# The first layer norm of blocks 1 to 3 of a fp32 encoder trunk, moved from VectorE to ScalarE and GpSimd

**Profile.** The page is one execution under the profiler, slowest core; times in us unless marked ns, Lnnn a source line. Parts: engine busy times, 40 slices in busy tenths (PEclk is TensorE's granted clock), DMA queues, the critical chain, the costliest instruction groups (busy, mean ns, idle before and its releaser), DMA issues.

```text
span 1710.7 us, 18981 instructions
## 1 busy us (share of the span) xinstructions
PE 1668.1 (98%) x7400; PEld 1377.1 (80%) x7400; DVE 977.3 (57%) x1055; ACT 581.5 (34%) x790; POOL 607.9 (36%) x413
## 2 busy tenths in 40 slices
PE   7999998999899999999989999999999999999998
PEld 5888886888788888888868888888888888888786
DVE  6648686696663443445655554444455443569666
ACT  5222333244333333333433333333333332432220
POOL 0000015102444564664447666656532000342002
PEclk9999999999999999999999999999999999999999
DMA  8533646736254564655556545554549444554542
GB/s 318 200 123 114 243 153 223 287 113 244 97 167 143 191 203 154 197 194 169 177 192 186 183 135 155 165 173 147 194 125 333 152 143 157 189 196 168 195 156 91
DMA packets 181929, 305.66 MB, mean 179 GB/s; under 512 B 7376, under 2 KB 131408, under 8 KB 172112
## 3 DMA queue, kind: packets, MB, share of 16 engines
q1 hardware_dynamic: 176464, 289.77, 50.6%
q0 software_dynamic: 2176, 8.39, 1.3%
q10 hardware_dynamic: 3200, 6.29, 1.0%
HBM read 216.86 MB, written 87.56 MB: 178 GB/s over the span
## 4 chain that ended last, share of the span: by engine, by line
PE 82%; DVE 6%; DMA 6%; POOL 3%; issue 1%; ACT 1%; SPq 1%; POOLq 0%; ACTq 0%
PE acc L977 41%; PE acc L1006 15%; PE acc L823 8%; PE turn L977 7%; PE acc L839 5%; PE turn L1006 5%; DMA raw<-fold_dram 1%; POOL ss_mix L673 1%; DMA wr<-w_gu 1%; DMA hf_dram<-ss_mix 1%; POOL rstd L787 1%; DVE split L1306 1%; DMA af_dram<-g 1%; DVE fa L1439 1%; DVE dw L1517 1%
## 5 line engine op out<-in xcount | busy, mean ns | idle before, releaser
L977 PE MATMUL acc<-fa,wf 128*128 128x512 f32 x1584 | 368.8, 392 | 5.7 <-DVE acc L1543 5.7
L977 PE MATMUL acc<-fb,wf 128*128 128x512 f32 x1584 | 364.7, 391 | 7.2 <-DVE g L1573 7.2
L977 PEld LDWEIGHTS acc<-fb,wf 128*128 128x128 f32 x1584 | 298.5, 189 | 69.6 <-issue 7.6
L977 PEld LDWEIGHTS acc<-fa,wf 128*128 128x128 f32 x1584 | 297.8, 189 | 67.8 <-DVE wf L1446 6.1
L1006 PE MATMUL acc<-dw,da 128*128 128x512 f32 x1386 | 316.5, 390 | 2.0 <-DVE dw L1517 1.9
L1006 PEld LDWEIGHTS acc<-dw,da 128*128 128x128 f32 x1386 | 259.9, 188 | 57.5 <-DVE dw L1517 3.9
L1446 DVE TENSOR_TENSOR wf<-wt,wf 128x512 fp32r<-128x512 f32 x132 | 128.4, 973 | 181.3 <-ACT wf L1139 181.1
L1446 DVE TENSOR_TENSOR wf<-wr,wf 128x512 fp32r<-128x512 f32 x176 | 172.9, 990 | 88.8 <-ACT wf L1139 88.4
L1139 ACT CAST wf<-wr 128x512 fp32r<-128x512 f32 x176 | 108.5, 618 | 230.7 <-PE acc L977 220.3
L673 POOL TENSOR_TENSOR wt<-wr,wt 128x512 f32<-128x512 f32 x88 | 126.5, 1438 | 148.9 <-DVE wf L1446 148.7
L839 PE MATMUL acc<-split,act_sb 128*128 128x512 f32 x768 | 177.4, 392 | 1.3 <-DVE split L1306 1.3
(11 more groups left out here) (106 smaller groups left out, 1639.6 us busy)
## 6 DMA issues: line engine op xcount, KB each, us to landing
wr<-w_gu SPq DMA_DIRECT2D x44, 1024.0 KB, 5.0
dar<-af_dram SPq DMA_DIRECT2D x56, 704.0 KB, 4.3
af_dram<-g SPq DMA_DIRECT2D x33, 512.0 KB, 4.0
raw<-w_in SPq DMA_DIRECT2D x16, 1024.0 KB, 5.0
raw<-fold_dram SPq DMA_DIRECT2D x16, 1024.0 KB, 5.7
fs<-hf_dram SPq DMA_DIRECT2D x14, 1024.0 KB, 7.3
dt_raw<-w_down SPq DMA_DIRECT2D x22, 512.0 KB, 5.7
wt_dram<-dt_t SPq DMA_DIRECT2D x22, 512.0 KB, 4.9
```

What stands on the lines that cost most here:

```text
L977: mm = nc.tensor.matmul(dst, wf[:, slot, a, k, :], fa[half][i][:, v, :, k, :], start=i < 2 and k == 0 and n3 == 0, stop=k == KC - 1 and n3 ...
```

**Starting point.**

| what | value |
|---|---|
| median of three runs | 1711.28 us |
| the profiled execution's own time | 1712.51 us |
| its span in the profile | 1710.7 us |
| PE (TensorE matmul) busy | 1668.1 us, 98% |
| DVE (VectorE) busy | 977.3 us, 57% |
| ACT (ScalarE) busy | 581.5 us, 34% |
| POOL (GpSimd) busy | 607.9 us, 36% |
| chain that ended last: PE, DVE, DMA, POOL | 82%, 6%, 6%, 3% |
| mean granted TensorE clock | 0.993 of full speed |

**Reference program.**

```python
def layer_norm(x, g, b):
    mu = jnp.mean(xf, axis=-1, keepdims=True)
    var = jnp.mean(jnp.square(xf - mu), axis=-1, keepdims=True)
    return (xf - mu) * lax.rsqrt(var + LN_EPS) * g + b

m = pool_mixer(h, a_w_in[j], a_w_group[j], a_scale[j], a_w_out[j])
h = layer_norm(ALPHA * h + m, ln_mix_g[i], ln_mix_b[i])
h = layer_norm(ALPHA * h + swiglu_ffn(h, ffn_w_gu[i], ffn_w_down[i]), ln_ffn_g[i], ln_ffn_b[i])
```

**Patch.** After VectorE has the mean and variance of a block and GpSimd the reciprocal root, GpSimd also forms `shift = 0 - mean * rstd`. ScalarE then computes `rstd * z + shift` of each row tile, and GpSimd multiplies the tile by g and adds b, each in an instruction of 128 x 1024. VectorE no longer applies this layer norm for the first three blocks; it still does so for the last one. GpSimd's instructions for row tiles 2 and 3 of block 1 stand between its `pair_sums`.

```diff
--- before.py
+++ after.py
@@ -138,6 +138,9 @@
         var_eps = sb("var_eps", [P, 2 * MT])
         rstd = sb("rstd", [P, 2 * MT])
         minus_half = sb("minus_half", [P, TT])
+        zeros = sb("zeros", [P, TT])
+        mean_rstd = sb("mean_rstd", [P, TT])
+        shift = sb("shift", [P, TT])
 
         acc = ctx.enter_context(nc.psum_tensor("acc", [P, 6, TOK], F32))
         turn = ctx.enter_context(nc.psum_tensor("turn", [P, 2, TOK], F32))
@@ -204,6 +207,11 @@
         var_ready = sem("var_ready")
         rstd_ready = sem("rstd_ready")
         centered = sem("centered")
+        zeros_ready = sem("zeros_ready")
+        mean_scaled = sem("mean_scaled")
+        shift_ready = sem("shift_ready")
+        normed = sem("normed")
+        gained = sem("gained")
         ln_applied = sem("ln_applied")
 
         tf_made = sem("tf_made")
@@ -676,6 +684,18 @@
                 pool.wait_ge(var_ready, s + 1)
                 nc.gpsimd.tensor_tensor(rstd[:, 0:TT], var_eps[:, 0:TT], minus_half[:], ALU.pow).then_inc(rstd_ready, 1)
 
+            def shift_of(s):
+                pool.wait_ge(rstd_ready, s + 1)
+                nc.gpsimd.tensor_tensor(mean_rstd[:], mv[:, 0:TT, 0], rstd[:, 0:TT], ALU.mult).then_inc(mean_scaled, 1)
+                pool.wait_ge(mean_scaled, s + 1)
+                sub(shift[:], zeros[:], mean_rstd[:]).then_inc(shift_ready, 1)
+
+            def apply(s, j):
+                pool.wait_ge(normed, s * TT + j + 1)
+                nc.gpsimd.tensor_tensor(z[:, j, :], z[:, j, :], gb[:, 0, :], ALU.mult).then_inc(gained, 1)
+                pool.wait_ge(gained, s * TT + j + 1)
+                nc.gpsimd.tensor_tensor(z[:, j, :], z[:, j, :], gb[:, 1, :], ALU.add).then_inc(ln_applied, 1)
+
             def tform(step):
                 pool.wait_ge(tf_landed, 16 * (step + 1))
                 if step:
@@ -748,11 +768,26 @@
                                     pattern=[[-1, P]], channel_multiplier=1).then_inc(ident_ready, 1)
             nc.gpsimd.memset(minus_half[:], -0.5).then_inc(half_ready, 1)
             pool.wait_ge(half_ready, 1)
+            nc.gpsimd.memset(zeros[:], 0.0).then_inc(zeros_ready, 1)
+            pool.wait_ge(zeros_ready, 1)
             rstd_of(0)
+            shift_of(0)
+            for j in range(TT):
+                apply(0, j)
             rstd_of(1)
-            for pi in range(TT):
-                pair_sums(pi)
+            shift_of(1)
+            apply(1, 0)
+            apply(1, 1)
+            pair_sums(0)
+            apply(1, 2)
+            pair_sums(1)
+            apply(1, 3)
+            pair_sums(2)
+            pair_sums(3)
             rstd_of(2)
+            shift_of(2)
+            for j in range(TT):
+                apply(2, j)
             unit_t123(0)
             unit_t4(0)
             unit_t123(1)
@@ -1139,6 +1174,12 @@
                 nc.scalar.copy(wf[:, (NP * n + i) % 8, 0].rearrange("p k n -> p (k n)"), w_source(n, i)
                                ).then_inc(wf_hi, 1)
 
+            def norm(s, j):
+                if j == 0:
+                    act.wait_ge(shift_ready, s + 1)
+                nc.scalar.activation(z[:, j, :], z[:, j, :], ACT.Identity, bias=shift[:, j:j + 1],
+                                     scale=rstd[:, j:j + 1]).then_inc(normed, 1)
+
             def mixer_block(b):
                 for i in range(PAIRS):
                     if i >= 1:
@@ -1155,6 +1196,9 @@
                     if b == 2 and i >= 1:
                         take_turn(i - 1, 0)
                         take_turn(i - 1, 1)
+                    if b:
+                        for j in ((0, 1), (2,), (3,), ())[i]:
+                            norm(b - 1, j)
                     if b == LAST and i >= 2:
                         form_hi(i - 2)
                 for i in range(PAIRS):
@@ -1369,6 +1413,8 @@
                 dve.wait_ge(stats_done, s * ADDS + ADDS)
 
             def aggregate(s):
+                if s:
+                    dve.wait_ge(normed, s * TT)
                 for j in range(TT):
                     nc.vector.bn_aggr(mv[:, j, :], stats[:, j].rearrange("p a b -> p (a b)")).then_inc(aggr_done, 1)
                 dve.wait_ge(aggr_done, s * TT + TT)
@@ -1379,7 +1425,7 @@
                                                op0=ALU.subtract, op1=ALU.mult).then_inc(centered, 1)
                 if j == 0:
                     dve.wait_ge(rstd_ready, s + 1)
-                dve.wait_ge(centered, s * TT + (j + 1))
+                dve.wait_ge(centered, j + 1)
                 nc.vector.scalar_tensor_tensor(out=z[:, j, :], in0=z[:, j, :], scalar=rstd[:, j:j + 1], in1=gb[:, 1, :],
                                                op0=ALU.mult, op1=ALU.add).then_inc(ln_applied, 1)
 
@@ -1466,9 +1512,6 @@
                         aggregate(b - 1)
                     if i >= 1:
                         d_lo(b, i - 1)
-                    if not first:
-                        for j in ((0, 1), (), (2,), (3,))[i]:
-                            apply(b - 1, j)
                     if b == LAST and i >= 2:
                         form_lo(i - 2)
                 for i in range(PAIRS):
@@ -1636,7 +1679,7 @@
                 nc.vector.scalar_tensor_tensor(out=zz, in0=zz, scalar=mv[:, r, 0:1], in1=gb[:, 0, :],
                                                op0=ALU.subtract, op1=ALU.mult).then_inc(centered, 1)
                 dve.wait_ge(rstd_ready, BLOCKS + r + 1)
-                dve.wait_ge(centered, BLOCKS * TT + r + 1)
+                dve.wait_ge(centered, TT + r + 1)
                 nc.vector.scalar_tensor_tensor(out=zz, in0=zz, scalar=rstd[:, r:r + 1], in1=gb[:, 1, :],
                                                op0=ALU.mult, op1=ALU.add).then_inc(ln_applied, 1)
```

**After the run.** The edit cost 1.3% of the run time.

The kernel after takes 1734.37 us (median of 4 runs, 1730.18 to 1735.04) against 1710.86 us before: a ratio of 1.0132 (95% interval 1.0114 to 1.0151). The profiled execution has a span of 1732.8 us, 22.1 us over that of before, at a mean granted clock of 0.988 against 0.993.

The account below looks back on a forecast made before the run. The prediction took TensorE, 98% busy, to bound the kernel. It added 16 us for late splits in three blocks and 5 us more in block 2: 1711.3 + 16 + 5 = 1732 us, 8 times in 10 between 1720 and 1742.

Parts of the forecast that it names:

- VectorE's layer norm costs TensorE nothing before the change: In block 1, VectorE's layer norm fills a hole before the copy of chunk 0 at 148.22 us, costing TensorE nothing.
- GpSimd holds VectorE for 6.2 us; less a slack of 0.9 us, TensorE waits 5.4 us in block 1: Block 1, pooled sums before hidden chunk 2's split: GpSimd's instructions hold VectorE 1.4 plus 4.8 us; TensorE waits 5.4 us.
- The wait of 5.4 us is what block 1 loses, and block 3 as much: Blocks 1 to 3: TensorE's 5.4 us wait in block 1 recurs at about that size in blocks 2 and 3, 16 us.
- 5 us more in block 2, because GpSimd's third pair of sums of turned rows starts later: Block 2, turned rows: row tile 3 adds 4.8 us or more of GpSimd work before the third pair; 5 us extra.
- The pattern repeats in each block: Blocks 2 and 3 lose about as much as block 1's 5.4 us to the late split, 16 us for the three.
- The way to the faster side: GpSimd overlaps pooled sums without holding them; block 2's 8 us turn waits shrink to about 3: 1706 us; faster, chance 0.04.

**Why the prediction held, and which of its steps did not.**

The forecast was 1732 us, between 1720 and 1742; 1734.4 us were measured against 1710.9 before. The main cause of the 23.5 us is the one that was predicted. GpSimd's two instructions of 128 x 1024 per row tile read SBUF and hold VectorE's two-input sums and small copies, so the weight split for hidden chunk 2 is late in blocks 1 and 3, the copies of turned rows are late in block 2, and TensorE stands. With ScalarE's scaling kept and GpSimd's multiplication and addition left out the kernel took 1705.2 us; with GpSimd as long busy, but filling the tiles instead of reading them, 1706.2 us; with the change whole, 1734.4 us.

- **VectorE's layer norm costs TensorE nothing before the change.** It filled a hole in blocks 1 and 3, and taking it away brought little: with GpSimd's part left out too, blocks 1 and 3 were shorter by 0.6 and 0.9 us.
- **GpSimd holds VectorE for 6.2 us; less a slack of 0.9 us, TensorE waits 5.4 us in block 1.** (The difference is 5.3 us.) The mechanism was right and the size a little high. The holds were 5.0 us (the copies 0.81 and 2.15 us, the sums 2.07 us), since GpSimd's reciprocal root took 1.04 us instead of 1.93 us with no VectorE instruction beside it and its work began earlier. TensorE waited 4.23 us in block 1 and 4.17 us in block 3.
- **The wait of 5.4 us is what block 1 loses, and block 3 as much.** This was too low: 6.9 and 8.6 us were measured. The prediction left out the clock. After the wait of 4.2 us in block 1 the granted clock was 0.50 for about 5 us, and hidden chunks 2 and 3 together took 2.6 us longer, in block 3 2.4 us. The Trainium skill describes the two states in "TensorE: Matmul & The Clock Gate", section "What's actually happening": a default of 1.2 GHz that activity lifts to 2.4 GHz. The trace agrees, with 0.50 behind the wait and 1.00 before and later. In block 3 VectorE also makes low parts of the next stage's operands; one of these took 3.69 us beside GpSimd (2.29 us later without it) and the small copy behind it 2.36 us, and TensorE waited another 2.52 us at its first outward chunk, until the split behind them ended at 397.7 us.
- **5 us more in block 2, because GpSimd's third pair of sums of turned rows starts later.** This step failed, though block 2's total (10.4 us forecast, 9.4 us measured) does not show it. From the end of the second pair of sums to the start of the third there were 5.2 us before and 6.05 us after: row tile 3's two instructions (289.70 to 294.57 us) ran almost wholly while the store of the second was under way anyway (issued at 288.88 us, and by the 4.7 us that the same store took before the change, landed at an estimated 293.6 us), and TensorE's two waits around it grew only from 4.60 and 2.37 us to 4.88 and 2.61 us. What block 2 paid instead came from the same holds, by another way. Hidden chunk 2 started 3.4 us later into the block: ScalarE's copies of turned rows stand behind its instruction that needs the pooled sums, and these were held here too (5.85 us for three), so that TensorE had a new wait of 2.51 us, with slow transposes behind it. After waits matmuls ran at the lower clock, with a granted 0.71, 0.65 and 0.67 over these stretches (6.71 us for 24 instead of 5.71 us, 4.46 and 4.20 us for 12 instead of 3.71 and 3.00 us). And 2.7 us were lost in the last outward chunks, half of it (1.35 us) in a new wait for VectorE's residual sum, which waited for the next rows. Their load starts when the stores of the finished rows have landed, and the last store was issued 75.8 us into the block instead of 66.3 us, at 306.77 us, 12.2 us after the last row tile was finished (294.57 us): it stands in SyncE's queue behind a load that waited for a VectorE split, which ended at 304.64 us.
- **The pattern repeats in each block.** It did, and independently: with the change made for block 2 alone the kernel took 1719.7 us, 8.8 us over before, and blocks 1 and 3 were as before.
- **The way to the faster side** (GpSimd's work overlaps the sums without holding them, 1706 us) names what happens if GpSimd does not read: 1706.2 us with fills. The number fits in part by chance, though: TensorE's waits for turned rows shrank from 8.0 to 6.5 us and not to 3, and half of the gain (3.3 us) came from the stretch behind the blocks. With reads, half the columns were enough to lose that gain (1711.9 us).

The total of 1732 us came out well partly by luck: the unforeseen clock and the extra wait of block 3 stood in for the 5 us that block 2's third pair of sums did not cost. Of the 6.5 us by which the profiled span without g and b is shorter than before, 1.3 us lie ahead of block 1, 2.1 us in the blocks and 3.1 us in the rest, where a wait of TensorE for VectorE, which ends at about 430 us, is 2.91 instead of 5.71 us; why that one varies was not settled.

**What to carry to other kernels.**

Before VectorE's work is moved to GpSimd, look at what VectorE runs at the same time: here those with two SBUF inputs waited out each GpSimd instruction that was running and read SBUF, so 2.56 us of VectorE's time became 4.8 us in which such an instruction of it cannot start. Put GpSimd's instructions where VectorE has a hole or reads one input from PSUM (before the change such an instruction of 128 x 512 took 0.68 us in the middle of a GpSimd one of 2.73 us), keep each short, and count the slack of the next thing that TensorE needs (0.9 us here) against the holds. To each TensorE wait of 4 us add what the lower clock costs behind it, here another 2.5 us.

**What was not expected of the hardware.**

- Small copies are held as long as large instructions: 128 x 32 took 2.33 us behind a GpSimd multiplication of 2.40 us, against 0.18 us alone. Beside fills, which only write, a copy was recorded at 0.91 us, but none of the sums was held (3.79 us for three).
- VectorE's busy time in the profile rose by 11.9 us although it had 24 instructions fewer, since a held instruction counts as busy. A higher busy time was not more work.
- A GpSimd power of 128 x 4 took 1.93 us beside a VectorE instruction with two inputs and 1.04 us without it, and the multiplication and the subtraction of 128 x 4 behind it 0.20 us each.
